# Separate pacing of the U and V rows of an expert layer behind a fused encoder block

### What is the reference?

```python
q = (hf @ wq).reshape(t, PEER_HEADS, 2, PEER_DKEY // 2)
scores = jnp.einsum('thpd,hpnd->thpn', q, keys)
top_s, top_i = lax.top_k(scores, 16)            # per half of the key
...                                             # 16 best of 16x16 sums per head: expert, gate
def block(args):                                # 128 tokens, 8 heads x 16 experts
    h_blk, e_blk, g_blk = args
    u = jnp.take(u_tab, e_blk, axis=0)          # 128 x 128 rows of 4 KB
    act = jax.nn.gelu(jnp.einsum('td,tkd->tk', h_blk, u), approximate=False) * g_blk
    vv = jnp.take(v_tab, e_blk, axis=0)         # as many of V
    return jnp.einsum('tk,tkd->td', act, vv)
```

### What does the change do?

U and V get tables of their own (`KINDS`, `CHOICE`), which multiply a unit's share. Each round between two choices has a fixed number of rows of each side, 256 in the second and third (184 U and 168 V in the first), divided among its units by these products. V no longer follows U at a fixed distance but keeps at least that distance. Gelu of a tile waits for the start of the tile before it, and the fetch of a tile's tokens waits for the sum three tiles earlier. No operation is added or taken away.

```diff
+AHEAD = 48
...
-def share(kind, b):
-    return SHARE[kind] * (1.0 + 0.7 * b if kind == "att" else 1.0)
+KINDS = {"U": {"prod": 0.5, "lev": 1.6, "wu": 1.0, "ws": 1.0, "o": 1.0, "og": 0.5, "att": 1.1, "ot": 1.0, "mix": 1.6,
+               "wo": 1.4, "ln": 0.4},
+         "V": {"prod": 1.3, "lev": 0.25, "wu": 0.5, "ws": 1.0, "o": 1.0, "og": 2.0, "att": 1.0, "ot": 1.0, "mix": 0.4,
+               "wo": 0.4, "ln": 2.0}}
+CHOICE = {"U": 0.3, "V": 1.3}
+
+def share(side, kind, b):
+    long = 1.0 + 0.7 * b if kind == "att" else 1.0
+    return SHARE[kind] * long * KINDS[side].get(kind, CHOICE[side])
...
-            run += share(kind, b)
-            want = P - 8 + round((T * (NB - 1) + 64 - P + 8) * run / total)
+            c = next(c for c in range(1, NB) if n <= cycle[c])
+            begin, end = cycle[c - 1] + 1, cycle[c] + 1
+            part = {side: sum(share(side, k, e) for k, e, _ in UNITS[begin:n + 1])
+                    / sum(share(side, k, e) for k, e, _ in UNITS[begin:end]) for side in ("U", "V")}
+            from_u, from_v = (P - 8, 0) if c == 1 else (T * (c - 1) + AHEAD, T * (c - 1) + AHEAD - P - LAG)
+            want = from_u + round((T * c + AHEAD - from_u) * part["U"])
+            more = from_v + round((T * c + AHEAD - P - LAG - from_v) * part["V"])
         dots.append(max(dots[-1], min(want, ready, dots[-1] + 8)))
+        edge = P * (toks[-1] // P + 1)
+        most = dots[-1] - P - LAG if toks[-1] % P or dots[-2] >= edge else toks[-1]
+        toks.append(max(toks[-1], min(more // 4 * 4, most // 4 * 4, edge, toks[-1] + 4)))
...
+    gelu = [max(dotted[n], begun[n - 1] if n else 0) for n in range(NT)]
...
+        asked.append(max(stored, late, summed[n - 3] + 2 if n > 2 else 0))
...
-                    if s == DOTTED[n]:
+                    if s == GELU[n]:
...
-                    if s == DOTTED[n] + 1:
+                    if s == GELU[n] + 1:
```

More of the change, by code:

```diff
@@ L75 @@
          "top": 3.5, "cand": 6.5, "sel": 6.5, "idx": 3.0}
-def share(kind, b):
-    return SHARE[kind] * (1.0 + 0.7 * b if kind == "att" else 1.0)
+KINDS = {"U": {"prod": 0.5, "lev": 1.6, "wu": 1.0, "ws": 1.0, "o": 1.0, "og": 0.5, "att": 1.1, "ot": 1.0, "mix": 1.6,
[6 more added lines that the diff above has]
+    return SHARE[kind] * long * KINDS[side].get(kind, CHOICE[side])
 def pace():
     first = UNITS.index(("idx", 0, 0))
-    last = UNITS.index(("idx", NB - 1, 0))
-    total = sum(share(kind, b) for kind, b, i in UNITS[first + 1:last + 1])
+    cycle = [UNITS.index(("idx", b, 0)) for b in range(NB)]
     dots, toks = [0], [0]
-    ready, run, lately = 0, 0.0, 0
+    ready, lately = 0, 0
     for n, (kind, b, i) in enumerate(UNITS):
@@ L94, in pace @@
             want = max(0, ready - TOPK) + round(TOPK * lately / 7) if ready else 0
-            want = min(want, P - 8)
+            want, more = min(want, P - 8), 0
         else:
-            run += share(kind, b)
-            want = P - 8 + round((T * (NB - 1) + 64 - P + 8) * run / total)
+            c = next(c for c in range(1, NB) if n <= cycle[c])
+            begin, end = cycle[c - 1] + 1, cycle[c] + 1
+            part = {side: sum(share(side, k, e) for k, e, _ in UNITS[begin:n + 1])
+                    / sum(share(side, k, e) for k, e, _ in UNITS[begin:end]) for side in ("U", "V")}
@@ L100, in pace @@
     while dots[-1] < P * NT:
         dots.append(min(P * NT, dots[-1] + 4))
-    dots += [P * NT] * 48
-    for s in range(1, len(dots)):
+    dots += [P * NT] * 120
+    for s in range(len(toks), len(dots)):
         edge = P * (toks[-1] // P + 1)
-        ready = dots[s] - P - LAG if dots[s] < P * NT else toks[-1] + 4
+        most = dots[s] - P - LAG if dots[s] < P * NT else P * NT
         if toks[-1] % P == 0 and dots[s - 1] < edge:
-            ready = toks[-1]
-        toks.append(max(toks[-1], min(ready // 4 * 4, edge, toks[-1] + 4)))
@@ L109, in pace @@
-    assert toks[-1] == P * NT and toks[-5] == P * NT
+            most = toks[-1]
+        toks.append(max(toks[-1], min(most // 4 * 4, edge, toks[-1] + 4)))
+        if toks[-1] == P * NT:
+            break
+    toks += [P * NT] * 4
+    dots = dots[:len(toks)]
+    assert toks[-1] == P * NT and dots[-1] == P * NT
     dotted = [next(s for s in range(len(dots)) if dots[s] >= P * (n + 1)) for n in range(NT)]
+    opened = [next(s for s in range(len(dots)) if dots[s] > P * n) for n in range(NT)]
@@ L111, in pace @@
     begun = [next(s for s in range(len(toks)) if toks[s] > P * n) for n in range(NT)]
     summed = [next(s for s in range(len(toks)) if toks[s] >= P * (n + 1)) for n in range(NT)]
-    fetch = []
+    gelu = [max(dotted[n], begun[n - 1] if n else 0) for n in range(NT)]
+    asked = []
     for n in range(NT):
@@ L116, in pace @@
         late = next(s for s in range(len(dots)) if dots[s] >= P * (n - 1) + 64) if n else 0
-        fetch.append(max(stored, late))
+        asked.append(max(stored, late, summed[n - 3] + 2 if n > 2 else 0))
     for n in range(NT):
-        assert begun[n] > dotted[n] and (n == 0 or begun[n] > summed[n - 1])
-        assert n < 3 or fetch[n] >= summed[n - 3] + 2
-        assert fetch[n] <= next(s for s in range(len(dots)) if dots[s] > P * n)
+        assert begun[n] > gelu[n] and (n == 0 or begun[n] > summed[n - 1])
+        assert asked[n] <= opened[n], (n, asked[n], opened[n])
+        assert n < 2 or gelu[n - 2] <= opened[n]
+        assert n < 2 * TT or summed[n - 2 * TT] <= cycle[n // TT] - 30
     place, upos, vpos = 0, [], []
@@ L133, in pace @@
                 place += 1
-    return dots, toks, dotted, begun, summed, fetch, upos, vpos
-DOTS, TOKS, DOTTED, BEGUN, SUMMED, FETCH, UPOS, VPOS = pace()
+    return dots, toks, gelu, begun, summed, asked, upos, vpos
+DOTS, TOKS, GELU, BEGUN, SUMMED, FETCH, UPOS, VPOS = pace()
 U_AT, V_AT = {p: k for k, p in enumerate(UPOS)}, {p: k for k, p in enumerate(VPOS)}
```

### Where does the old version spend its time?

One profiled execution on the slowest core, in us unless ns is written; L12 is line 12 of the kernel. 1 busy time (PEld: TensorE's weight loads), 2 busy tenths in 40 slices (PEclk: granted clock), 3 DMA queues, 4 the chain that ended last, 5 costly groups with the idle time before them and its releaser, 6 DMA issues.

```text
span 4345.3 us, 36196 instructions
## 1 busy us (share of the span) xinstructions
PE 2571.3 (59%) x11704; PEld 1545.4 (36%) x11704; DVE 2409.2 (55%) x5821; ACT 470.2 (11%) x925; POOL 2257.3 (52%) x2086
## 2 busy tenths in 40 slices
PE   7769553356695547656796676656694543333354
PEld 5557442234373334343463343433362220000011
DVE  4221687766535678665536887655435884444400
ACT  2210111021100111121101111111100000000000
POOL 1000133456654446666654566656752557777765
PEclk9859776667697778876797787777797765556567
DMA  3204456679897779989998899889995879999998
GB/s 131 86 24 159 173 210 222 224 250 330 326 408 286 272 278 385 354 305 365 348 412 321 320 359 381 295 323 351 339 403 216 316 274 367 364 365 364 368 374 321
DMA packets 371020, 1300.57 MB, mean 299 GB/s; under 512 B 39824, under 2 KB 69520, under 8 KB 365712
## 3 DMA queue, kind: packets, MB, share of 16 engines
q0 software_dynamic: 294912, 1073.87, 66.1%
q1 hardware_dynamic: 70160, 211.80, 13.3%
q10 hardware_dynamic: 5760, 12.59, 0.8%
HBM read 1285.12 MB, written 12.98 MB: 299 GB/s over the span
## 4 chain that ended last, share of the span: by engine, by line
PE 26%; DVE 23%; POOL 16%; issue 14%; DMA 7%; DVEq 6%; another core or an unknown queue 4%; ACT 3%; ACTq 0%; POOLq 0%; SPq 0%
DVE ring L883 9%; POOL ring L600 9%; PE bank L1197 9%; POOL ring L588 7%; PE bank L1207 4%; PE bank L1186 4%; DMA ring<-in_ev,idxT 4%; PE bank L1406 2%; PE bank L1371 2%; DMA ring<-in_eu,eidx 2%; DVE arena L944 1%; DVE arena L836 1%; DVE nm L1069 1%; PE bank L1356 1%
## 5 line engine op out<-in xcount | busy, mean ns | idle before, releaser
L588 POOL DMA_INDIRECT ring<-in_eu,eidx x1024 | 1122.9, 1097 | 1530.8 <-DVE gate L1155 849.8
L883 DVE CUSTOM_DVE_ANT_0 ring<-ring,h_cur 128x1024 f32<-128x1024 f32 x1024 | 1216.3, 1222 | 422.5 <-DMA ring<-in_eu,eidx 410.8
L600 POOL DMA_INDIRECT ring<-in_ev,idxT x1024 | 1122.7, 1096 | 536.4 <-issue 294.3
L1186 PE MATMUL bank<-ring,wide 128*32 128x512 f32 x4096 | 770.8, 878 | 906.9 <-DMA ring<-in_ev,idxT 825.7
L1197 PE MATMUL bank<-arena,wslot 128*128 128x256 f32 (+1 forms) x3248 | 758.3, 393 | 82.3 <-ACT arena L675 26.7
L1197 PEld LDWEIGHTS bank<-arena,wslot 128*128 128x128 f32 (+1 forms) x3248 | 631.1, 197 | 249.1 <-issue 141.8
L1186 PEld LDWEIGHTS bank<-ring,wide 128*32 128x32 f32 x4096 | 149.9, 140 | 1360.3 <-issue 1317.7
L1207 PE MATMUL bank<-arena 128*128 128x128 f32 x1408 | 245.1, 340 | 73.6 <-ACT arena L719 27.2
L1207 PEld LDWEIGHTS bank<-arena 128*128 128x128 f32 x1408 | 223.9, 247 | 105.6 <-issue 53.6
L1371 PE MATMUL bank<-arena 128*128 128x64 f32 x528 | 115.7, 402 | 167.9 <-ACT arena L751 150.4
L1085 DVE TENSOR_TENSOR arena<-arena,bank 128x256 f32<-128x256 f32 x64 | 24.1, 418 | 293.1 <-PE bank L1197 215.1
(11 more groups left out here) (218 smaller groups left out, 2308.6 us busy)
## 6 DMA issues: line engine op xcount, KB each, us to landing
wslot<-in_w_mix SPq DMA_DIRECT2D x32, 1536.0 KB
wslot<-in_w_pq SPq DMA_DIRECT2D x64, 576.0 KB
wslot<-in_w_qkv SPq DMA_DIRECT2D x48, 512.0 KB
wslot<-in_w_fqk SPq DMA_DIRECT2D x32, 512.0 KB
wslot<-in_w_out SPq DMA_DIRECT2D x8, 2048.0 KB
ring<-in_eu,eidx POOLq DMA_INDIRECT x1024
ring<-in_ev,idxT POOLq DMA_INDIRECT x1024
wslot<-in_w_z SPq DMA_DIRECT2D x16, 512.0 KB
```

The lines of the kernel that those rows point to most:

```text
L588: pool.indirect_dma_start(out=ring[:, UPOS[k] % NR, :], out_offset=None, in_=eu, in_offset=bass.IndirectOffsetOnAxis(ap=eidx[:, n % (2 * T ...
L600: pool.indirect_dma_start(out=ring[:, VPOS[k] % NR, :], out_offset=None, in_=ev, in_offset=bass.IndirectOffsetOnAxis(ap=idxT[:, n % (2 * T ...
L883: dve.tensor_tensor_reduce(out=row, in0=row, in1=h_cur[:, n % 3, :], scale=1.0, scalar=0.0, op0=ALU.mult, op1=ALU.add, accum_out=dots[:, n ...
L1186: last = pe.matmul(BY[k][32 * j:32 * j + 32, :], wide32[:, at:at + 32], ring[:, VPOS[4 * q + j] % NR, k * 512:(k + 1) * 512], start=(m == ...
```

### How long did it take before?

| | us |
|---|---|
| measured, median of 3 (lowest to highest) | 4325.22 (4314.43 to 4332.78) |
| the profiled execution | 4347.07 |
| span of its profile | 4345.3 |
| busy: TensorE / VectorE / GpSimd / ScalarE | 2571.3 / 2409.2 / 2257.3 / 470.2 |

### Faster or slower?

Slower: a run takes 0.93% more time than it did.

The changed kernel takes 4374.46 us (median of 10 runs, 4348.72 to 4388.65) beside 4333.38 us for the kernel before in the same comparison: 1.0093 of it by the means, 95% interval 1.0069 to 1.0117. It is slower by about 0.9%. The profiled execution's span is 4385.6 us, 40.3 us more than before.

What follows compares the result with a forecast made beforehand. It took transfers to bind merge and tail, and the order of work to bind choice and projection. 205 us of dot products less 165 us for moved gathers, plus some 35 us for V rows, led to 4250 us, range 4130 to 4370.

Steps and rivals of the forecast that it cites:

- The choices give back 240 us: In the choices and projections: 205 us of dot products leave VectorE, and some 35 us of V rows' queueing behind U rows goes.
- The choices keep 28 + 36 + 21 = 85 U rows: In the choices and projections of blocks 1 to 3: by the shares, U rows fall from about 253 to about 85.
- VectorE's chain sets the end of the choices: In the choices and projections: 168 dot products at 1222 ns, 205 us of VectorE, leave the stages its chain ends.
- 118 rows move into other stages: Net some 118 gathers move into transfer-bound stages, about 30 more in the tail, at 1.4 us each: 165 us paid.
- The other side: Choice bound by latency: half of 205 us back, all 165 us paid, about 4390 us; chance of slower 0.20.

### Why the prediction of 4250 us was wrong

The forecast was a gain of 75 us; the kernel lost some 41. The main cause: GpSimd takes its gathers (of rows of the expert tables U and V) in order, and ahead of V rows that are ready its queue holds U rows of a choice of experts that isn't made yet. In the changed kernel U uses up its chosen rows in the merge, so GpSimd stands at the next U row until VectorE has written that head's gates, the weights of its chosen experts (once for 67.45 us, 218.9 us in the three choices together). The V rows behind it stand too (the next one went out 0.30 us after the stand), and TensorE waits for them ahead of its next projection or query product. The kernel before stood there about as long, 229.0 us if one wait of 64.84 us without a named end is counted. The prediction gave this wait no term, and the change left it in place: the choices were to give back 240 us and gave back 82.6.

With the chosen U rows held back for 8 units (steps of the schedule), and every stage and the tail keeping exactly the same numbers of U and V rows, these waits fell to 9.0 us, the choices gave back 184.1 us (893.1 against 1077.2 before the change), and the kernel went from 1.0093 (1.0069 to 1.0117) to 0.9922 (0.9893 to 0.9951) of the kernel before. The standing queue thus costs the changed kernel 1.7%, some 74 us; without it the change would have been a gain of 0.8%, less than half of what was forecast. What the stand costs the kernel before was not measured by itself.

The steps of the prediction, point by point:

- **The choices give back 240 us: 205 us of dot products and some 35 us because V rows no longer queue behind U rows there.** This is the step that failed. V rows still queued, behind U rows that couldn't start, and 82.6 us came back; with those U rows held it was 184.1 us. TensorE's wait for V rows in the choices fell only from 347.7 to 285.8 us, and with the held rows to 191.8 us. The 825.7 us of which the 35 us were to be a small part is the wait of the whole kernel; 448.3 us of it lie in the tail.
- **The choices keep 28 + 36 + 21 = 85 U rows.** Wrong. It counted by the shares and left out that `want` is capped at the rows already chosen. U runs into that cap in the merge, at exactly 256, 512 and 768 rows, so each choice keeps the 48 U rows of `AHEAD`, 144 in all. The cap itself was the sign of the trouble: a side that arrives at it ahead of a stage enters the stage with nothing to gather.
- **VectorE's chain sets the end of the choices, so dot products taken out come back in full (205 us).** Wrong in size. With the dot products of the choices cut to 64 of 1024 columns in the kernel before, VectorE's busy time there fell by 248 us, the choices by 83 us and the kernel by 65 us (one execution). Three quarters of the time did not come back. The window read for the choices, with a DMA share of 0.72, was also emptier than they are as a whole (0.80, 0.90 and 0.75).
- **118 rows move into other stages, and at 1.4 us each 165 us are paid there.** Near in the sum, by luck: only 54 rows net left the choices, and the other stages grew by 127 us. Attention took 43 more rows and 66.8 us, 1.55 us a row; the tail 32 more rows and 53.3 us, 1.67 us a row; the delta rule and merge took 21 fewer and still grew by 6.9 us.
- **The other side: the choice is bound by latency, half of the 205 us comes back and all 165 us are paid, 4390 us.** That is nearly the sum that came out (83 back, 127 paid). The latency that the runs show is GpSimd's stand for the result of the choice's chain, and an order of the queue takes most of it away.

Left once the queue no longer stands is no gain of the split itself. With even shares and the same rows per round the kernel took 0.9908 (0.9882 to 0.9934) of the kernel before, the same within the intervals as the split with held rows (0.9922). The traces show why: against even shares, the split with the hold has choices 59.8 us shorter (893.1 against 952.9 us, 36 rows fewer), but attention 53.6 us longer (634.4 against 580.8, 44 rows more), the delta rule 25.2 us longer (605.6 against 580.4, 24 rows more), and the merge no shorter (497.0 against 490.9, 32 rows fewer). Of the two tables, U's alone with the fixed rounds took 1.0191 (1.0173 to 1.0210), so V's table is worth about 1% where GpSimd stands for U rows.

The wait for the gates is no measure by itself. The kernel before has 229.0 us of it with the unnamed wait; with the same hold it has 134.0 us and took 1.0123 (1.0099 to 1.0147), most likely because V at a fixed distance is held with U. What even shares with fixed rounds gain over the kernel before was not taken apart. Their choices took 952.9 against 1077.2 us with 18 rows fewer and no wait for the gates, but V has its own pace there, and the rows are also spread differently over the rounds.

The Trainium skill, page "DMA: Bandwidth & Descriptors", section "SWDGE vs HWDGE vs iDMA", states that of the queues for transfers issued by GpSimd only one is allocated. The profile's page agrees as far as it shows it: all gathers, 294912 packets, stand under one queue, q0.

### What carries over to other kernels?

When two streams share one in-order queue and one ring, look for the point at which one of them runs out of work that is allowed to start: its next item blocks the other stream, and the profile shows it as a wait of the issuing engine for a producer far away, followed by a gather of the other stream with no wait of its own. Order the queue so that an item enters it only when it will be ready by the time it is reached, and let the other stream fill the gap. Look for such a wait in the kernel before as well: one that stands in both kernels makes no difference between them, and can still be what holds a gain back. Moving work between stages gained nothing by itself here, where a row cost the stage that took it about what the other gave back; price both from stages, not from busy time.

### What did the runs show of the hardware?

The transfers' rate differs between stages at a full DMA share: 359 GB/s in the changed kernel's tail (share 0.96), which holds mostly gathers of 4 KB rows, and 401 GB/s in its window from 1200 to 1300 us, in the merge (share 1.01), where weight blocks of 1.5 and 2 MB run beside them. That the weight blocks make the difference was not tested.

The Trainium skill, page "DMA: Bandwidth & Descriptors", section "Bandwidth", gives about 358 GB/s as the share of one core when both cores of a memory domain stream, and up to 425 GB/s measured with one core alone. This kernel runs on one core: the merge's 401 GB/s agrees with the second figure as a bound, and why the tail stays at 359 GB/s no run here shows.
